# The fullest of 32 experts gets a pass of its own with 128 places, and the gather is spread over two passes

## The edit

**A wide pass.** VectorE finds the fullest expert among positions 2 to 31 (`max`, `max_index`), loads its number into a register and swaps it with the expert at position 14 (`WIDE`): in a list `order`, from which SP now reads each pass's expert before it issues the loads, and in the columns of counts, ranks, biases and weights. Pass 14 has 128 places. Its weight matmuls take all 128 tokens as stationary operand and write two PSUM banks, so the column halves no longer share the array. The table counts one extra pass less for it.

**Rotated order.** The experts now start with 16 (16 to 31, then 0 to 15); `iota_e`, the biases and `b_down` are rotated with them. Expert 0 stands at position 16 before the swap.

**Half gathers.** `xe` becomes two buffers. Each pass gathers half of the next pair's tokens' columns (`gathers = [(own,)]`), where before every second pass gathered all of them. `select_pair` moves to the other pass of the pair, ahead of `gate_step`.

**Loop.** The 32 passes are now three rounds of four, five passes written out (12 to 16), three rounds of four, and three written out.

```diff
-            def expert_pass(ps, j, own, chunks, parity, gathers):
+            def wide_pass(chunks):
+                def weights(banks, lhs, c0, c1):
+                    for s, loaded, value, k in chunks(c0, c1):
+                        pe.wait_ge(loaded, value)
+                        for i in range(HALF):
+                            for n in range(2):
+                                ins = mm(bank[banks[n]][:, :], lhs[:, k + i, :], by_k[s][:, i, n * 512:(n + 1) * 512],
+                                         start=(k + i == 0), stop=(k + i == KT - 1))
+                        ins.then_inc(chunk_used, 1)
...
+                pe.wait_ge(main.xe_ready, WIDE + 1)
+                tokens = xe[pair_of(WIDE)[0]]
+                weights(ROWS_WIDE, tokens, 0, 2)
+                pe.wait_ge(main.y_ready, WIDE + 1)
...
+                turn_wide(2 * WIDE + 1)
+                weights(ROWS_WIDE, tokens, 2, 4)
+                pe.wait_ge(main.g_ready, WIDE + 1)
+                turn_wide(2 * WIDE + 2)
+                pe.wait_ge(main.selected, WIDE + SELECTED[0])
+                pe.wait_ge(main.added, WIDE * KT + KT)
+                gather((0, 1))
+                turn_selection(main)
+                pe.wait_ge(main.mid_ready, WIDE + 1)
+                weights(DOWN_WIDE, gs_wide, 4, 6)
+
+            def expert_pass(ps, j, pair, own, chunks, parity, *gathers, wide_back=False):
...
                 if gathers:
                     pe.wait_ge(ps.added, j * KT + 4)
-                    gather(gathers)
+                    gather(*gathers)
                 pe.wait_ge(ps.added, j * KT + 5)
                 turn_selection(ps)
...
+            link(v.max(most[:, :], cnt[:, EARLY_EXPERTS:E]))
+            link(v.max_index(most_at[:, :], most[:, :], cnt[:, EARLY_EXPERTS:E]))
...
+            largest = bass.ds(dve.value_load(swap_i[0:1, 0:1], min_val=0, max_val=E - 1), 1)
...
+            swap_columns(order[:, :].unsqueeze(1), 1)
+            v.tensor_copy(order_i[:, :], order[:, :]).then_inc(order_ready, 1)
...
+            sp.wait_ge(order_ready, 1)
+            rounds = (E - early) // UNROLL
+            with sp.Fori(0, rounds) as i:
+                for u in range(UNROLL):
+                    load_expert(sp.value_load(order_i[0:1, bass.ds(i * UNROLL + (early + u), 1)], min_val=0, max_val=E - 1),
+                                early + u, i)
...
+            nov_wide = nov[:, WIDE:WIDE + 1]
+            link(v.tensor_scalar(nov_wide, nov_wide, -1.0, 0.0, ALU.add, ALU.max))
```

More of the change, by code:

```diff
@@ L28 @@
 UNROLL = 4
+WIDE = 14
+PEELED = 2
 EXTRA_SLOT = 2
@@ L147, in hybrid_step @@
         regE = sb("regE", [P, max(2 * D + H * T, (KT + 2) * T + MAX_OV * E)])
+        order, order_i = sb("order", [P, E]), sb("order_i", [P, E], I32)
+        most, most_at = sb("most", [P, 8]), sb("most_at", [P, 8], U32)
+        swap, swap_i = sb("swap", [P, 2 * KT]), sb("swap_i", [P, 1], I32)
+        rk_upper = sb("rk_upper", [P, NB + 1])
         w00 = sb("w00", [NS, MH])
@@ L609, in misc_step @@
                 elif kind == "bias":
[L611 removed]
+                    pe.wait_ge(ld_bias, 64)
                     for j in range(KT):
@@ L813, in turn_rows, with gather @@
                 ins.then_inc(ps.turned, 1)
-            def gather(width):
-                for f in range(KT):
+            def gather(halves, places=slice(0, P)):
+                width = places.stop - places.start
+                for f in [i * HALF + j for i in halves for j in range(HALF)]:
                     for b in range(NB + 1):
                         mm(bank[GATHER_BANK + f // HALF][:, (f % HALF) * width:(f % HALF + 1) * width],
-                           x2[:, b, f * P:(f + 1) * P], Ssel[:, b, 0:width], start=(b == 0), stop=(b == NB))
+                           x2[:, b, f * P:(f + 1) * P], Ssel[:, b, places], start=(b == 0), stop=(b == NB))
             def turn_selection(ps):
@@ L826, in turn_selection, with scatter @@
                 ins.then_inc(ps.gathered, 1)
-            def scatter(ps, n, parity, pairs, rows_copied=None):
+            def scatter(ps, n, parity, pairs, rows_copied=None, wide=False):
                 if pairs[0] == 0:
@@ L867, in _ @@
             pe.wait_ge(pair_ready, 1)
-            gather(P)
+            gather((0, 1))
             pe.wait_ge(main.selected, 1)
@@ L881, in _, with main_pass, main_chunks @@
             pe.wait_ge(pw_ready, KT)
-            with pe.Fori(0, ROUNDS) as i:
-                for u in range(UNROLL):
[L884 to L889, removed]
+            def main_pass(q, i=0):
+                def main_chunks(c0, c1):
+                    loads = 16 * UNROLL * PER_EXPERT // SLOTS
+                    return [(r % SLOTS, slot_loaded[r % SLOTS], i * loads + expert_loads(r), HALF * (r % 2))
+                            for r in range(q * PER_EXPERT + c0, q * PER_EXPERT + c1)]
+                if q == WIDE:
+                    return wide_pass(main_chunks)
+                pair, own = pair_of(q)
+                gathers = [(own,)] if q < E - 1 else []
+                expert_pass(main, i * UNROLL + q, pair, slice(own * CAP, (own + 1) * CAP), main_chunks, (q + 1) % 2,
+                            *gathers, wide_back=(q == WIDE + 1))
+            with pe.Fori(0, FIRST_ROUNDS) as i:
+                for u in range(UNROLL):
+                    main_pass(u, i)
+            for q in range(WIDE - PEELED, SECOND):
+                main_pass(q)
+            with pe.Fori(0, SECOND_ROUNDS) as i:
+                for u in range(UNROLL):
+                    main_pass(SECOND + u, i)
+            for q in range(THIRD, E):
+                main_pass(q)
             pe.wait_ge(main.xe_ready, E + 1)
@@ L1318, in up_step, with add_y @@
                 v.scalar_tensor_tensor(gs, us, 1.0, sg, ALU.add, ALU.mult).then_inc(ps.mid_ready, 1)
-            def add_y(ps, n, pairs=range(HALF)):
+            def add_y(ps, n, pairs=range(HALF), banks=SCATTER):
                 for j in pairs:
@@ L1324, in add_y @@
                         f = i * HALF + j
-                        v.tensor_tensor(hTv[:, f, :], hTv[:, f, :], bank[SCATTER[j][i]][:, 0:T], ALU.add)\
+                        v.tensor_tensor(hTv[:, f, :], hTv[:, f, :], bank[banks[j][i]][:, 0:T], ALU.add)\
                             .then_inc(ps.added, 1)
@@ L1374, in _, with main_pass @@
             link(v.tensor_copy(wtsv[:, :, E], wtsv[:, :, bass.ds(e, 1)].rearrange("p b e -> p (b e)")))
[L1376 to L1379, removed]
+            def main_pass(q, i=0):
+                nonlocal vlink
+                j = i * UNROLL + q
+                vlink = chained(dve, main.vector_step, base=j * STEPS)
+                if q == WIDE:
+                    wide_pass()
+                else:
+                    if pair_of(q)[1] == 0 and q < E - 1:
+                        dve.wait_ge(main.gathered, j + 1)
+                        if q + 2 == WIDE:
+                            select_tokens_wide()
+                        else:
+                            select_pair(j + 2)
                     gate_step(main, j, bass.ds(j, 1))
-                    if u % 2 == 1:
-                        select_pair(j + 1)
-                    select(main, bass.ds(j + 1, 1), bass.ds(j + 1, 1))
+                    if q + 1 == WIDE:
+                        select_wide()
+                    else:
+                        select(main, bass.ds(j + 1, 1), bass.ds(j + 1, 1))
                     silu_step(main, j)
@@ L1637, in _, with gathered_out @@
                 pw_out(f)
-            def gathered_out(ps, item, parity, width=0):
+            def gathered_out(ps, item, parity, pair, halves, places=slice(0, P)):
                 act.wait_ge(ps.gathered, item + 1)
[L1642 to L1645, removed]
+                width = places.stop - places.start
+                for i in halves:
+                    a(xe[pair][:, i * HALF:(i + 1) * HALF, places],
+                      bank[GATHER_BANK + i][:, 0:HALF * width].rearrange("p (f c) -> p f c", f=HALF), ACT.Copy)
                 a(SWT[parity], bank[SELECT_BANK][:, 0:T], ACT.Copy).then_inc(ps.xe_ready, 1)
```

183 lines of the change are left out of this document (152 added, 31 removed).

## What the kernel has to compute

```python
logits = x @ w_router + b_router
top_v, top_i = lax.top_k(logits, 4)
wts = softmax(top_v)
# for every expert e and each of its tokens:
g = minimum(x @ w_gate[e] + b_gate[e], 7.0)
u = clip(x @ w_up[e] + b_up[e], -7.0, 7.0)
y = ((u + 1) * (g * sigmoid(1.702 * g))) @ w_down[e] + b_down[e]
# y, times the token's weight for e, is added to the token's row
```

## The kernel as it stood

| | |
|---|---|
| median of 3 runs (range) | 1345.36 us (1342.54 to 1346.42) |
| profiled execution, its own time | 1345.91 us |
| its span, first to last instruction | 1344.2 us |
| TensorE busy share | 96% |
| DMA bytes | 468.19 MB |
| mean granted TensorE clock | 0.983 |

### Its profile

The page is one execution under the profiler, slowest core; times in us unless marked ns, Lnnn a source line. Parts: engine busy times, 40 slices in busy tenths (PEclk is TensorE's granted clock), DMA queues, the critical chain, the costliest instruction groups (busy, mean ns, idle before and its releaser), DMA issues.

```text
span 1344.2 us, 17202 instructions
## 1 busy us (share of the span) xinstructions
PE 1289.4 (96%) x6701; PEld 689.2 (51%) x6701; DVE 395.5 (29%) x1064; ACT 229.6 (17%) x423; POOL 21.3 (2%) x50
## 2 busy tenths in 40 slices
PE   7999999999999999999999999999999999999997
PEld 5876777887343443434444343443434344343466
DVE  2423632225223322223322222232222332222245
ACT  2322322113111110111121111102111111111123
POOL 2000120000000000000000000000000000000000
PEclk9999999999999999999999999999999999999998
DMA  9632475932999999999999999999999999999920
GB/s 265 215 103 86 158 249 206 344 157 75 413 419 422 427 429 428 429 429 428 429 428 429 428 429 428 429 429 429 428 429 427 429 429 429 429 428 429 422 84 33
DMA packets 71540, 468.19 MB, mean 348 GB/s; under 512 B 6638, under 2 KB 40732, under 8 KB 46164
## 3 DMA queue, kind: packets, MB, share of 16 engines
q1 hardware_dynamic: 65968, 456.42, 82.5%
q0 software_dynamic: 2544, 9.08, 2.0%
q10 hardware_dynamic: 2996, 2.26, 0.6%
HBM read 461.91 MB, written 5.83 MB: 348 GB/s over the span
## 4 chain that ended last, share of the span: by engine, by line
PE 90%; DVE 5%; DMA 2%; issue 2%; ACT 1%; DVEq 0%; POOL 0%; SPq 0%; ACTq 0%
PE bank L804 52%; PE bank L578 16%; PE bank L819 7%; PE bank L839 4%; DVE hT L1325 3%; PE bank L911 2%; PE bank L812 2%; DMA out_dram<-ring 1%; DVE regC L1300 1%; DMA ring<-in_w_up_dram 1%; DVE regC L1317 1%; PE bank L825 0%; PE bank L598 0%; PE bank L753 0%; PE bank L930 0%
## 5 line engine op out<-in xcount | busy, mean ns | idle before, releaser
L804 PE MATMUL bank<-ring,regC 128*64 128x512 f32 x3168 | 709.6, 604 | 8.5 <-DVE hT L1325 7.4
L804 PEld LDWEIGHTS bank<-ring,regC 128*64 128x64 f32 x3168 | 225.9, 139 | 440.7 <-issue 435.0
L1300 DVE TENSOR_TENSOR regC<-bank,biasT 128x512 f32<-128x512 f32 x66 | 45.4, 688 | 662.4 <-PE bank L812 662.4
L578 PE MATMUL bank<-regA,ring 128*128 128x264 f32 x896 | 210.7, 392 | 0.0
L578 PEld LDWEIGHTS bank<-regA,ring 128*128 128x128 f32 x896 | 168.6, 191 | 36.4 <-issue 5.6
L1325 DVE TENSOR_TENSOR hT<-hT,bank 128x264 f32<-128x264 f32 x272 | 98.2, 424 | 48.1 <-PE bank L839 48.1
L819 PE MATMUL bank<-regC,regB 128*128 128x128 f32 (+1 forms) x864 | 101.2, 277 | 0.0
L819 PEld LDWEIGHTS bank<-regC,regB 128*128 128x128 f32 x864 | 97.8, 192 | 5.9 <-issue 5.9
L1652 ACT ACTIVATE regD<-bank 128x512 f32<-128x512 f32 x66 | 39.4, 597 | 253.0 <-PE bank L804 253.0
L839 PE MATMUL bank<-regE,regD 64*128 64x264 f32 x544 | 78.7, 408 | 0.7 <-ACT regD L1661 0.7
L839 PEld LDWEIGHTS bank<-regE,regD 64*128 64x128 f32 x544 | 46.9, 186 | 37.9 <-issue 32.3
(11 more groups left out here) (278 smaller groups left out, 583.4 us busy)
## 6 DMA issues: line engine op xcount, KB each, us to landing
ring<-in_w_up_dram SPq DMA_DIRECT2D x66, 2048.0 KB, 18.2
ring<-in_w_down_dram SPq DMA_DIRECT2D x66, 2048.0 KB, 20.8
ring<-in_w_gate_dram SPq DMA_DIRECT2D x66, 2048.0 KB, 15.3
ring<-in_w_in_dram SPq DMA_DIRECT2D x28, 1024.0 KB, 5.4
out_dram<-ring POOLq DMA_DIRECT2D x9, 512.0 KB, 5.2
ring<-in_state_gla_dram POOLq DMA_DIRECT2D x8, 512.0 KB, 5.0
ring<-in_w_o_dram SPq DMA_DIRECT2D x4, 1024.0 KB, 7.1
ring<-in_w_ple_gate_dram SPq DMA_DIRECT2D x2, 2048.0 KB, 18.9
```

Source lines behind the costliest of these rows:

```text
L578: ins = mm(zbank((kind, f))[:, 0:T], front[s][:, k, half * P:(half + 1) * P], rhs[:, k, :], start=(k == 0), stop=(k == KT - 1))
L804: ins = mm(bank[b][n * CAP:(n + 1) * CAP, :], lhs(k + i), by_k[s][:, i, n * 512:(n + 1) * 512], start=(k + i == 0), stop=(k + i == KT - 1))
L1300: return v.tensor_tensor(out, v_in, bias.to_broadcast([P, HALF, 2, CAP]), ALU.add)
```

## Forecast, written ahead of the run

TensorE set the pace, transfers just under it; after the change the transfers bound the loop. Last landing 1246.2, plus 2 of stopped stream and 6 to the loop's end, 1254.2, plus 50.7 of tail: 1305 us, range 1299 to 1312.

## Timing with the edit

Faster: a run takes 2.8% less time than it did.

The changed kernel takes 1306.78 us in the median of four runs (1305.45 to 1309.44), and the kernel before, run beside it, 1343.95 (1341.89 to 1346.42): a ratio of 0.9723, with an interval of [0.9701, 0.9745]. It is 37 us faster; the prediction was 1305. The profiled execution took 1306.44, its span is 1304.7, and its mean granted clock 0.995.

A forecast was written before the change was run, and what follows sets the result against it.

The forecast's parts named there:

- Extra pass: 33rd pass, after the loop: its table comes out empty, taking 31.25 us from the chain and six chunks from the transfers.
- Half gathers: Each ordinary pass: the half gather covers TensorE's pause for VectorE by 0.5 us; a pass takes 27.4 us, clock drops go.
- The rival of the uncovered wait: Half gather doesn't cover the wait for VectorE; a 1 us pause in each pass gives 1323 us; chance 0.06.
- Wide pass: Position 14: 96 whole-array matmuls at 0.438 us, 42.0, plus the parts round them, 55.2 us; next pass's scatter 1.4 more.
- the dear wide pass: Rival: the wide pass's matmuls take 0.592 us each, adding 14.8 us, all counted, for 1320; chance 0.14.
- Ring and catching up: TensorE meets the transfers before position 14, falls back 25.8 us, the stream stops 2 us; TensorE catches up after 13 passes.
- the us beyond the ring: At the wide pass: about 32 us between landing and last use, where the ring allows 31; stream stops about one us.
- the one for SP's load: At the wide pass: one more us of stopped stream if SP's load of the expert's number, 1.06 us, falls into it.
- Start: Before the loop: VectorE's added 7.0 us and moved 1.3 end at 342.7, before 346.56; cost zero, otherwise 5 us at most.
- Last landing: Chunk 191, last of the 32 passes: 1246.2 us if the stream never stops, plus 2 of stop; loop ends 6 later.
- Code: the peeled passes are new instructions … zero: Written-out passes in the loop: new code costs zero, read from the extra pass, which went on 0.9 us after 1263.92.
- Waits for chunks lower the clock: Rival: TensorE's waits for chunks in the loop bring clock drops; two in some passes give 1350; chance 0.10, 0.04 ending slower.

The follow-up runs named there:

- e1: Changed kernel with its wide pass, but gathering whole pairs in every second pass again, as before; 1333.15 us, ratio 0.9933 to the kernel before.
- e2: Changed kernel without the wide pass: half gathers kept, nothing swapped, extra pass after the loop again; 1337.81 us, ratio 0.9958 to the kernel before.
- e6: e2 with the 32 passes in one hardware loop of eight rounds of four, none written out; 1333.01 us, ratio 0.992.
- e3: Changed kernel with the wide pass at position 6 instead of 14; 1317.11 us, ratio 0.9803 to the kernel before.
- e4_pad1: Changed kernel with the three selection transposes of each normal pass done twice, no value changed; 1313.86 us, ratio 0.9775 to the kernel before.
- e8: e2 with passes 17 to 31 all written out; 1336.44 us, ratio 0.9942 to the kernel before.
- e0_after: The changed kernel itself run once more, unaltered, as base for the runs beside it; 1305.43 us, ratio 0.9713 to the kernel before.

## Looking back

### Why the prediction was right, point by point

*Extra pass.* Right: gone from the chain and from the transfers. e1 and e2 with e6 show that the two losses belong together: in the kernel before TensorE and transfers end within 20 us of each other at the end of the loop, and to lower one alone uncovers the other.

*Half gathers.* 27.4 predicted, 27.51 measured. The cover held in every ordinary pass but the last, which has no gather, and the nine clock drops of the earlier trace rows are gone; e1, with the pauses back, has seven. The rival of the uncovered wait is out.

*Wide pass.* 55.2 predicted, 53.64 measured. The matmul's price was right (0.438 and 0.435), so the dear wide pass of 0.592 is out; 96 of them made 0.4 of the 1.6 us too much, and the parts round them 1.2: the scatter with its wait took 2.9 (738.13 to 741.03) instead of 3.6, the transposes 2.1 instead of 2.4, the whole gather with its selection 5.73 instead of 5.9. The next pass's scatter took 1.98 and 1.78 instead of 1.09 twice, 1.6 more for the 1.4 predicted.

*Ring and catching up.* Right: TensorE met the transfers in pass 12, the stream stopped around chunks 97 to 102 for 2.0 us in sum, and TensorE waited again in passes 27 to 31, with 30 to 36 us from issue to landing. That the 2 us fit to the tenth is luck in part: the wide pass threw TensorE back by 24.2 and not 25.8, TensorE still had 2.0 us to make up when it began, and no run separates the us beyond the ring from the one for SP's load. e3 and e4_pad1 show that this depends on the place.

*Start.* Right in its effect: VectorE's added work does not stand on the chain between 333 and 384 us.

*Last landing.* This is the term that was mis-sized: 1248.2 predicted, 1249.4 measured. The step that failed is "Code: the peeled passes are new instructions … zero". The extra pass, from which I read it, shows nothing of it: in the kernel before no packet is fetched on q8 between 446.9 and 1283.1 us, and the extra pass goes on at 1264.79. In the loop the code shares the DMA engines with a stream that never pauses, and what a piece of a chunk loses is not made up while the stream runs (at the stop the late pieces catch up: gap 2.9 at chunk 90, 1.5 at chunk 100). e8 against e6 puts such a loss at 3.4 us of time. In the changed kernel's own landings it is one step of 1.5 us at chunk 111 (857.7), 4 us behind the fetch at 853.3, and 0.2 at chunk 191; the stop took the 2.0 that were predicted, and chunk 60 had landed 0.4 earlier than in the kernel before, which leaves the 1.2. In e0_after, the same program, the steps behind the stop are 0.67, 0.61 and 1.02 us, within 5 us of the fetches at 827.1, 853.4 and 1242.2. From the landing to the end of the loop 6.3 us passed instead of 6.0, and the tail was 50.7 as read.

*Waits for chunks lower the clock.* Out: TensorE did wait, twice in such a pass and 0.76 us each on average, and the clock stood at 1.00 through all of it. In the kernel before, and in e1, pauses of about 2 us were followed by the lower clock about half the time. The Trainium skill, TensorE: Matmul & The Clock Gate, section "HAM oscillation — how this bites in real kernels", describes waits for DMA of 3 to 5 us at each K-tile, all followed by a cold start; no wait for a chunk in this loop is so long, and the trace doesn't bear out its carrying over to short ones.

### What to carry to other kernels

Where two resources end within a few per cent of each other, sum both for the change and for each of its parts: two edits that gain 0.7% and 0.4% alone gained 2.8% together, because each lowered what the other left standing. Before a long step that pauses the consumer of a ring is put anywhere, work out how far the consumer is behind at that place and how much the ring still holds, and how many steps are left to win it back; eight positions earlier or later cost 6 to 12 us here. Unrolled code in a loop that keeps the DMA engines full wasn't free here: look at the instruction queue's row and at the gap between a transfer's first and last piece.

### What was not expected of the hardware

Fourteen instruction packets of 16 KB, 0.23 MB in all, went with a last landing 3.2 us later in e2 than in e6, and the gap between pieces, once opened, stayed while the stream ran on: 5.0 us at chunk 100 of e2 and 5.1 at chunk 170. A repeated set of three transposes took 0.52 us where the set alone is 0.37.
